# Three norms of an encoder's mixing stage: sums by two wide products with a matrix of ones, full-width reciprocals

**Trace summary.** One profiled execution on the slowest core, in us unless ns is written; L12 is line 12 of the kernel. 1 busy time (PEld: TensorE's weight loads), 2 busy tenths in 40 slices (PEclk: granted clock), 3 DMA queues, 4 the chain that ended last, 5 costly groups with the idle time before them and its releaser, 6 DMA issues.

```text
span 1800.3 us, 23432 instructions
## 1 busy us (share of the span) xinstructions
PE 1783.8 (99%) x8176; PEld 1468.7 (82%) x8176; DVE 876.2 (49%) x1145; ACT 760.7 (42%) x1011; POOL 1037.7 (58%) x513
## 2 busy tenths in 40 slices
PE   9999999999999999999999999999999999999998
PEld 7888888888688888888888888888886888888886
DVE  8444442279866444432254444322997564444112
ACT  6333332257864333322243333222677543333222
POOL 4444457769475444457744444576893754444674
PEclk9999999999999999999999999999999999999999
DMA  6232223332123233233332332333211232232332
GB/s 199 94 104 93 89 79 97 111 100 65 48 71 106 93 96 102 79 83 97 119 102 93 100 98 81 88 97 120 80 53 53 90 105 93 93 103 75 88 97 70
DMA packets 53722, 166.67 MB, mean 93 GB/s; under 512 B 6048, under 2 KB 6304, under 8 KB 53664
## 3 DMA queue, kind: packets, MB, share of 16 engines
q1 hardware_dynamic: 52832, 164.31, 29.4%
q10 hardware_dynamic: 832, 1.57, 0.2%
HBM read 163.76 MB, written 2.10 MB: 92 GB/s over the span
## 4 chain that ended last, share of the span: by engine, by line
PE 98%; issue 0%; DVE 0%; ACT 0%; DMA 0%; POOL 0%; POOLq 0%; SPq 0%; DVEq 0%; ACTq 0%
PE bank L1359 31%; PE bank L1361 31%; PE bank L1360 31%; PE bank L1568 1%; PE bank L1556 1%; PE bank L1544 1%; PE bank L1546 0%; PE bank L1545 0%; PE bank L1398 0%; PE bank L1581 0%; DMA stage<-w_gu 0%; PE bank L1389 0%; PE bank L1441 0%; PE bank L1449 0%; PE bank L1445 0%
## 5 line engine op out<-in xcount | busy, mean ns | idle before, releaser
L469 POOL TENSOR_TENSOR w_lo<-stage,w_hi 128x1024 fp32r<-128x1024 f32 x350 | 860.6, 2460 | 703.8 <-ACT w_hi L599 703.7
L599 ACT ACTIVATE w_hi<-stage 128x1024 fp32r<-128x1024 f32 x350 | 370.5, 1060 | 879.9 <-PE bank L1361 879.7
L1359 PE MATMUL bank<-xs_hi,w_hi 128*128 128x512 f32 (+1 forms) x1696 | 657.4, 388 | 0.0
L1361 PE MATMUL bank<-xs_hi,w_lo 128*128 128x512 f32 (+1 forms) x1696 | 656.5, 387 | 0.0
L1360 PE MATMUL bank<-xs_lo,w_hi 128*128 128x512 f32 (+1 forms) x1696 | 656.4, 387 | 0.0
L1359 PEld LDWEIGHTS bank<-xs_hi,w_hi 128*128 128x128 f32 x1696 | 318.5, 188 | 65.9 <-issue 1.6
L1361 PEld LDWEIGHTS bank<-xs_hi,w_lo 128*128 128x128 f32 x1696 | 318.5, 188 | 65.2
L1360 PEld LDWEIGHTS bank<-xs_lo,w_hi 128*128 128x128 f32 x1696 | 318.6, 188 | 64.3
L966 DVE TENSOR_TENSOR work<-bank,rstd 128x512 f32<-128x512 f32 x176 | 120.5, 690 | 404.9 <-PE bank L1361 404.4
L1359 PE MATMUL bank<-h_hi,w_hi 128*128 128x512 f32 x704 | 273.9, 389 | 0.0
L1360 PE MATMUL bank<-h_lo,w_hi 128*128 128x512 f32 x704 | 273.9, 389 | 0.0
(11 more groups left out here) (174 smaller groups left out, 1182.5 us busy)
## 6 DMA issues: line engine op xcount, KB each, us to landing
stage<-w_gu SPq DMA_DIRECT2D x174, 512.0 KB, 3.3
stage<-w_down SPq DMA_DIRECT2D x64, 384.0 KB, 3.1
stage<-w_down SPq DMA_DIRECT2D x64, 320.0 KB, 2.9
stage<-w_in SPq DMA_DIRECT2D x24, 512.0 KB, 3.3
stage<-w_out SPq DMA_DIRECT2D x16, 512.0 KB, 3.3
stage<-w_in SPq DMA_DIRECT2D x8, 256.0 KB, 2.7
out<-result SPq DMA_DIRECT2D x8, 256.0 KB, 2.3
stage<-w_gu SPq DMA_DIRECT2D x4, 256.0 KB, 3.4
```

What stands on the lines that cost most here:

```text
L469: nc.gpsimd.tensor_tensor(w_lo[:, r, :], stage[:, r, :], w_hi[:, r, :].bitcast(F32), ALU.subtract).then_inc(split, 1)
L599: nc.scalar.activation(w_hi[:, r, :], stage[:, r, :], ACT.Copy).then_inc(hi_made, 1)
L1359: nc.tensor.matmul(to, wh, mh, start=first, stop=False)
L1361: return nc.tensor.matmul(to, wl, mh, start=False, stop=last)
```

**Timings so far.**

- time, median of 3 runs: 1802.97 us
- the profiled execution: its time, its span: 1802.08 us, 1800.3 us
- PE (TensorE) busy: 1783.8 us, 99%
- DVE (VectorE) busy: 876.2 us, 49%
- ACT (ScalarE) busy: 760.7 us, 42%
- POOL (GpSimd) busy: 1037.7 us, 58%
- the chain that ended last: PE 98%
- summing groups, L1389: 3.8 and 1.9 us busy, 32 and 16 records
- spreading, L1398: 8.3 us busy, 64 records, 48 of them in the layers
- granted TensorE clock, mean: 0.999 of full speed

**Task.**

```python
def layernorm(x, g, b):
    mu = jnp.mean(xf, axis=-1, keepdims=True)
    var = jnp.mean(jnp.square(xf - mu), axis=-1, keepdims=True)
    y = (xf - mu) * lax.rsqrt(var + EPS)
    return (y * g + b)
...
    h = rmsnorm(x, mix_norm[l])
    u = h @ w_in[l]
    y_conv = conformer_conv(u[..., :c0], ...)          # ends in silu(layernorm(h, ln_g, ln_b))
    y_attn = windowed_gqa_sink(u[..., c0:c1], ...)
    y = jnp.concatenate([rmsnorm(y_conv, out_norm_conv[l]),
                         rmsnorm(y_attn, out_norm_attn[l])], axis=-1)
    x = x + y @ w_out[l]
```

**Modification.** All three norms are now made as the norms of the feed-forward blocks were: ScalarE rounds the summed squares to a high part, VectorE makes the low part, TensorE multiplies both with a 128x128 matrix of ones and so has the sum of each token on every partition, ScalarE takes the root of all 128x512 values, and VectorE their reciprocal in place, in two halves. Nothing is spread any more in the layers. Attention's root and reciprocal come ahead of the layer norm's. The statistics stand after (2, 0), (2, 2) and (7, 3) of the attention tiles, the last of them, the conv group's, thus ahead of the channel tiles; VectorE's evictions, scalings and splits are reordered. The final norm keeps its columns and spreading. Cut to its core:

```diff
-ROOTS = ["ffn1", "mix", "var", "attn", "conv", "ffn2"]
-
-
-
-BY_TOKEN = ["var", "attn", "conv"]
+ROOTS = ["ffn1", "mix", "attn", "var", "conv", "ffn2"]
+SUMS = ["ffn1", "mix", "var", "attn", "conv", "ffn2"]
...
+        attn_hi, attn_lo = y_hi[:, NC - 1, :], y_lo[:, NC - 1, :]
...
-            def root(l, name, by_token=False):
+            def root(l, name):
 
                 act.wait_ge(stat_made, stat_no(l, name) + 1)
-                act.wait_ge(rstd_made, root_no(l, name) + 1)
-                to, source = (std_token[:], stat_bank[name][:, 0:NB]) if by_token else (std[:], stat_bank[name][:])
+                if name != "var":
+                    act.wait_ge(rstd_made, root_no(l, name) + 1)
                 count = D_CONV if name in ("attn", "var", "conv") else D_MODEL
-                nc.scalar.activation(to, source, ACT.Sqrt, bias=eps[:], scale=1.0 / count).then_inc(std_made, 1)
+                nc.scalar.activation(rstd[:] if name == "attn" else std[:], stat_bank[name][:], ACT.Sqrt, bias=eps[:],
+                                     scale=1.0 / count).then_inc(std_made, 1)
+
+            def token_root(l, name):
+
+                act.wait_ge(stat_made, stat_no(l, name) + 1)
+                count = D_MODEL
+                nc.scalar.activation(std_token[:], stat_bank[name][:, 0:NB], ACT.Sqrt, bias=eps[:],
+                                     scale=1.0 / count).then_inc(token_std_made, 1)
 
             def high_sum(l, name):
 
-                act.wait_ge(sq_added, (sum_no(l, name) + 1) * ND)
+                act.wait_ge(sq_added, (x_sum_no(l, name) + 1) * ND)
                 nc.scalar.activation(sum_hi[:], sq_sum[:], ACT.Copy).then_inc(sum_high, 1)
+
+            def high_channel_sum(ready, count):
+
+                act.wait_ge(ready, count)
+                nc.scalar.activation(sum_hi[:], channel_squares[0], ACT.Copy).then_inc(sum_high, 1)
...
+                    if c == NC - 1:
+                        high_channel_sum(squares_added, (l + 1) * (NC - 1))
                     nc.scalar.activation(squares[:, c, :], y_attn[:, c, :], ACT.Square).then_inc(y_squared, 1)
-                root(l, "var", by_token=True)
+                act.wait_ge(result_added, (l * 2 + 1) * (NC - 1))
+                nc.scalar.activation(attn_hi, squares[:, 0, :], ACT.Copy).then_inc(sum_high, 1)
+                root(l, "attn")
+                root(l, "var")
 
                 def activate_channels(c):
 
@@ -867,7 +884,6 @@
                     act.wait_ge(y_split, l * 3 * NC + 2 * NC + c + 1)
                     nc.scalar.activation(own if c else channel_squares[0], own, ACT.Square).then_inc(y_squared, 1)
 
-                root(l, "attn", by_token=True)
                 mix_high(16)
                 activate_channels(0)
                 for c in range(1, NC):
@@ -875,8 +891,9 @@
                     square_results(c - 1)
                 square_results(NC - 1)
                 mix_high(17)
+                high_channel_sum(result_added, (l + 1) * 2 * (NC - 1))
                 mix_high(18)
-                root(l, "conv", by_token=True)
+                root(l, "conv")
...
             def low_sum(l, name):
 
                 dve.wait_ge(sum_high, sum_no(l, name) + 1)
-                nc.vector.tensor_tensor(sum_lo[:], sq_sum[:], sum_hi[:].bitcast(F32), ALU.subtract).then_inc(sum_split, 1)
+                if name == "attn":
+                    nc.vector.tensor_tensor(attn_lo, squares[:, 0, :], attn_hi.bitcast(F32),
+                                            ALU.subtract).then_inc(sum_split, 1)
+                    return
+                of = channel_squares[0] if name in ("var", "conv") else sq_sum[:]
+                nc.vector.tensor_tensor(sum_lo[:], of, sum_hi[:].bitcast(F32), ALU.subtract).then_inc(sum_split, 1)
 
             def recip(l, name):
                 dve.wait_ge(std_made, root_no(l, name) + 1)
@@ -947,15 +969,17 @@
             def rstd_ready(l, name):
                 dve.wait_ge(rstd_made, root_no(l, name) + 2)
 
-            def token_recip(l, name):
+            def recip_in_place(l, name, half):
+
+                at = (rstd if name == "attn" else std)[:, half * SEQ // 2:(half + 1) * SEQ // 2]
                 dve.wait_ge(std_made, root_no(l, name) + 1)
-                nc.vector.reciprocal(rstd_token[:, int(name != "var"), :], std_token[:]).then_inc(rstd_made, 1)
-
-            def take_rstd(copy, spread_value, name):
-
-                dve.wait_ge(spread, spread_value)
-                nc.vector.tensor_copy(rstd[:], stat_bank[name][:]).then_inc(rstd_copied, 1)
-                dve.wait_ge(rstd_copied, copy + 1)
...
                 def scale_channels(c):
 
                     dve.wait_ge(y_squared, l * 3 * NC + c + 1)
-                    nc.vector.tensor_tensor(y_conv[:, c, :], y_conv[:, c, :], stat_bank["var"][:],
+                    nc.vector.tensor_tensor(y_conv[:, c, :], y_conv[:, c, :], std[:],
                                             ALU.mult).then_inc(ln_scaled, 1)
 
-                def add_result_squares(n):
-
-                    for c in range(1, NC):
+                def add_result_squares(n, first=1, end=NC):
+
+                    for c in range(first, end):
                         dve.wait_ge(y_squared, (l * 3 + 1 + n) * NC + c + 1)
                         if c > 1:
                             dve.wait_ge(result_added, (l * 2 + n) * (NC - 1) + c - 1)
@@ -1292,13 +1316,13 @@
                     split_attention(c, 1)
                 add_channel_squares(2)
                 add_channel_squares(3)
-                add_result_squares(0)
-                token_recip(l, "var")
-                dve.wait_ge(spread, spread_no(l, "var") + 1)
-                for c in range(NC):
-                    scale_channels(c)
-                token_recip(l, "attn")
-                take_rstd(2 * l, spread_no(l, "attn") + 1, "attn")
+                add_result_squares(0, 1, 2)
+                low_sum(l, "var")
+                add_result_squares(0, 2, NC)
+                low_sum(l, "attn")
+                recip_in_place(l, "attn", 0)
+                recip_in_place(l, "attn", 1)
+                rstd_ready(l, "attn")
 
                 def split_channels(c):
 
@@ -1309,18 +1333,28 @@
                                                    ALU.subtract).then_inc(y_split, 1)
 
                 out_a(0)
+                out_a(1)
+                recip_in_place(l, "var", 0)
+                recip_in_place(l, "var", 1)
+                rstd_ready(l, "var")
+                scale_channels(0)
+                scale_channels(1)
+                out_a(2)
                 split_channels(0)
-                out_a(1)
-                out_a(2)
-                for c in range(1, NC):
+                scale_channels(2)
+                out_a(3)
+                split_channels(1)
+                scale_channels(3)
+                for c in range(2, NC):
                     split_channels(c)
                     out_a(2 + c)
                 add_result_squares(1)
-                out_a(6)
-                out_a(7)
+                low_sum(l, "conv")
+                for half in range(2):
+                    out_a(6 + half)
+                    recip_in_place(l, "conv", half)
                 own(l, turn(OUT_A_TURN + ND - 1))
-                token_recip(l, "conv")
-                take_rstd(2 * l + 1, spread_no(l, "conv") + 1, "conv")
+                rstd_ready(l, "conv")
 
                 def split_new_x(m):
 
@@ -1331,7 +1365,7 @@
 
                 for m in range(ND):
                     out_summed(20, m)
-                    nc.vector.tensor_tensor(in_bank(m)[:], in_bank(m)[:], rstd[:], ALU.mult).then_inc(out_scaled, 1)
+                    nc.vector.tensor_tensor(in_bank(m)[:], in_bank(m)[:], std[:], ALU.mult).then_inc(out_scaled, 1)
...
-            def x_statistic(l, name):
+            def split_statistic(l, name):
 
                 pe.wait_ge(sum_split, sum_no(l, name) + 1)
                 every = ones_r[:]
-                nc.tensor.matmul(stat_bank[name][:], every, sum_hi[:], start=True, stop=False)
-                nc.tensor.matmul(stat_bank[name][:], every, sum_lo[:], start=False, stop=True).then_inc(stat_made, 1)
-
-            def sum_tokens(to, of):
-
+                high, low = (attn_hi, attn_lo) if name == "attn" else (sum_hi[:], sum_lo[:])
+                nc.tensor.matmul(stat_bank[name][:], every, high, start=True, stop=False)
+                nc.tensor.matmul(stat_bank[name][:], every, low, start=False, stop=True).then_inc(stat_made, 1)
+
+            def spread_factors(l, name, to=None):
+
+                pe.wait_ge(token_rstd_made, 1)
+                to = to or stat_bank[name]
                 for b in range(NB):
-                    last = nc.tensor.matmul(to[:, b:b + 1], of[:, b * P:(b + 1) * P], ones[:, 0:1],
-                                            start=True, stop=True)
-                last.then_inc(stat_made, 1)
...
-                    channel_variance()
...
```

(54 more changed lines are left out.)

**Effect.** Run time went up by 0.71%.

The changed kernel took 1815.16 us (median of 6 runs, 1814.12 to 1815.61) against 1801.84 us for the kernel before in the same rounds: a ratio of 1.0071, interval 1.0061 to 1.0082. It is slower by 13.3 us. The profiled execution took 1815.49 us with a span of 1813.5 us, 13.2 us over the span before.

The account below looks back on a forecast made before the run. The prediction took TensorE, busy 99% of the span, to bound the kernel. Against 8 us less TensorE work stood a longer chain and its waits, netting a loss of 4 us a layer, 8 us in both: 1811 us, range 1803 to 1818.

Parts of the forecast that it names:

- TensorE's work was to shrink by 8 us over six norms: TensorE, all six norms: summing groups and spreadings removed, 10.8 us, less wide products added, 2.8 us; 8 us less work.
- The chain through VectorE was to get longer by some 6 us: Full-width reciprocals delay the layer norm's first scaling to 507.6 us; additions of squares end near 518.7 instead of 512.6 us.
- TensorE was to idle 5 us there, and smaller waits to eat most of the gain before: TensorE at the conv statistic: arrival about 515 us, sums at about 520.1; 5 us idle, plus waits for banks behind late evictions.
- The sum: Channel product starts at about 520.6 instead of 514.75 us, less 1.8 us of statistic and spreading: 4 us lost a layer.
- The overlap that would have kept the 8 us of saved work: Rival: conv sums are ready when TensorE comes, 8 us kept, 1795 us; faster by over 0.2% had chance 0.12.

**Why the prediction was right.**

The main cause: TensorE reaches the conv group's statistic, which now stands ahead of the whole channel product, 5.25 us in each layer before its sums are split (the wait that the trace of the changed kernel puts down to the split of the sums: 10.5 us in both layers), and the matmuls behind that wait run at half clock. The sums are late because two full-width reciprocals on VectorE, 3.4 us each, now stand ahead of the layer norm's scaling. The forecast was 1811 us in a range of 1803 to 1818, with slower as the likely side; measured were 1815.16 us against 1801.84 us.

- **TensorE's work was to shrink by 8 us over six norms.** A norm was counted as 1.34 us (1.8 us for summing and spreading, less 0.46 us for two wide products). With the conv group's norm alone in the new form the first layer's output stages took 1.41 us less, and the kernel 1799.92 us, 2.1 us less than before (a ratio of 0.9985, 0.9976 to 0.9995). So the term held for this norm; for the other two it was not measured alone.
- **The chain through VectorE was to get longer by some 6 us.** Its steps came close to the forecast: the layer norm's reciprocal ends at 507.16 us (near 507.5 forecast), ScalarE starts on the scaled channels 5.79 us later than before, the additions of squares end at 518.37 us (518.7), the sums are split at 520.15 us (520.1). The last one is so close because two small errors cancel: the additions ended 0.3 us earlier than counted, and rounding and split took 1.78 us instead of some 1.4 us.
- **TensorE was to idle 5 us there, and smaller waits to eat most of the gain before.** Measured were 5.25 us, and ahead of it 1.59 us at attention's first eviction and 0.33 us at attention's statistic; TensorE's last matmul ahead of the channel tiles or their statistic starts at 514.57 us, against 514.52 us in the kernel before, so the smaller waits and restarts ate all of the gain. The 5.25 us can be added up: before, the sums were there 3.5 us ahead of TensorE (512.58 against 516.12 us). Now the additions end 5.79 us later, rounding and split, which the column sums did not need, take 1.78 us, and TensorE is there 1.17 us earlier: 5.79 + 1.78 + 1.17 - 3.5 = 5.24.
- **What was left out: the clock.** The sum was a loss of 4 us a layer, 8 us in both (the channel product some 5.85 us later, less the 1.8 us of statistic and spreading that had stood behind its start), and 13.3 us came. After the wait the first matmuls stood 0.43 us apart instead of 0.23 at a granted clock of 0.50, the level of 1.2 GHz; at 0.23 the wide products and the nine matmuls behind them would have taken about 2.1 us less in each layer. With TensorE kept busy by matmuls for nothing during the same wait, the kernel took 1810.37 us, 4.8 us less. Without the slow matmuls the loss is thus 8.5 us, close to the 8 us of the sum. The range had no term for them, so it is its width that holds 1815.16 us. The Trainium skill, "TensorE: Matmul & The Clock Gate", section "Wait — 56ns, not 53.3ns?", gives N / 1.2 GHz from start to start for the slow level, 426.7 ns at N = 512; the trace agrees with 0.43 us.
- **The rivals.** That the place of the statistic is the whole fault fails: with the statistic behind the second channel tile the kernel took 1810.27 us, since the root, the reciprocal and the new x behind it stayed late and TensorE waited for evictions and weights instead. That attention's place ahead of the layer norm is the fault fails too: with the two exchanged it took 1812.65 us, with a wait of 6.0 us at attention's first eviction in place of the 5.25 us. That the wide form is dear in itself fails with the 1799.92 us for the conv group's norm alone. With the layer norm's reciprocal cut to 8 columns a half the kernel took 1808.35 us, with attention's cut as well 1806.65 us. The overlap that would have kept the 8 us of saved work and given 1795 us did not come: the sums were 5.25 us late.

What stays open is how much of the loss the reciprocals alone would give back: with both cut, the scalings ran into GpSimd's work (2.7 us for the first instead of 0.68 us), so a wait of 3.6 us and the half clock remained. That the rest would vanish if the scalings kept clear of GpSimd was not tried, and the full-width roots and the new order of the evictions were not tried by themselves.

**What to carry to other kernels.**

On a kernel bound by one engine, replacing its small steps by fewer wide ones pays only if the chain through the other engines still ends before that engine gets there: for the conv group's norm, whose sums were ready in time, 1.4 us a layer less work came without a new wait (1799.92 us), and the same form for all three norms cost 13.3 us. A 128x4 reciprocal of 0.18 us that becomes 128x512 costs 3.4 us of latency on VectorE, and exchanging two of them only moved the wait. A wait of several microseconds on TensorE has to be priced with the matmuls behind it: here 5.25 us of idleness cost another 2.4 us by the clock.

**What the runs showed of the hardware that I had not expected.**

- The granted clock fell in or just behind idle stretches of 5.25, 3.24, 3.60 and 6.0 us, and not at those of 1.59 or 1.82 us. In the changed kernel it was still 1.00 between 515 and 517 us, with TensorE idle, 0.71 on average between 517 and 519 us, 0.50 between 519 and 523 us, and back at 1.00 after 525 us, by which time TensorE had worked again for over 4 us. With the layer norm's reciprocal cut to 8 columns a half (the stretch of 3.24 us) it was still 1.00 up to 519 us, and fell when TensorE had already started again at 519.08 us.
- A multiplication on VectorE with both operands in SBUF took 0.68 us while GpSimd stood still and, with both reciprocals cut, 2.7 us when it began just after a GpSimd operation of 2.39 us had. Before, the same scaling read its factor from PSUM (0.68 us each, with GpSimd idle). The Trainium skill, "SBUF — State Buffer", section "Who interferes with whom", says that a VectorE instruction with two SBUF inputs contends with a GpSimd instruction that reads SBUF, and that whichever starts first decides who is blocked; the run agrees, as 0.68 us added to the 2.16 us that were left of GpSimd's operation makes 2.8 us. The changed kernel itself pays a little of this: the split ahead of the conv statistic took 1.08 us beside a GpSimd operation that had begun at 517.24 us, against 0.69 us for the same split for the layer norm.
